# Expert blocks: the gated rows transposed on VectorE instead of TensorE

## What was changed

The four TensorE transposes of g into a PSUM tile GT and the VectorE copy from GT to gT go. VectorE now writes gT from g in SBUF by sixteen transposes, one for each pair of 32-partition groups (r of the input, q of the output). Each one takes 32 partitions x 128 elements: for each of the four k a 32x32 square, of columns q\*128 + 4\*i + k. gT then holds in partition p and plane k column 4\*p + k of g, as before. VectorE waits before the next g until gT is written. The PSUM tile GT and the step "gT" of TensorE go.

```diff
-        GT = ctx.enter_context(nc.psum_tensor("e_GT", [P, 512], F32))
...
-        ype = Steps(sem("e_y_pe_steps"), ["gT", "y0", "y1"])
+        ype = Steps(sem("e_y_pe_steps"), ["y0", "y1"])
...
-            def turn_g(b):
-                eng.wait_ge(*dve.after("g", b))
-                eng.wait_ge(*ydve.after("gT", b - 1))
-                for k in range(KE):
-                    mm = eng.transpose(GT[:, k * P:(k + 1) * P], g[:, k:DE:KE], ident)
-                mm.then_inc(*ype.done("gT"))
...
                 product("h1", b, s, j, place)
-                if not first:
-                    turn_g(b - 1)
                 loaded("w3", b, s, j)
...
             def rest(b, s, j):
-                turn_g(b)
                 second(b, s, j, place_of(b))
...
             def turned(b):
-                eng.wait_ge(*ype.after("gT", b))
+                eng.wait_ge(*dve.after("g", b))
                 eng.wait_ge(*ype.after("y1", b - 1))
-                eng.tensor_copy(gT[:, :, :], GT[:, :].rearrange("p (k t) -> p k t", k=KE)).then_inc(*ydve.done("gT"))
+                for q in range(QUARTERS):
+                    for r in range(QUARTERS):
+                        ins = eng.transpose(gT[q * QUARTER:(q + 1) * QUARTER, :, r * QUARTER:(r + 1) * QUARTER],
+                                            g[r * QUARTER:(r + 1) * QUARTER, q * DE // QUARTERS:(q + 1) * DE // QUARTERS]
+                                            .rearrange("p (i k) -> p k i", k=KE))
+                ins.then_inc(*ydve.done("gT"))
...
                 eng.wait_ge(*pe.after("h3", b))
+                eng.wait_ge(*ydve.after("gT", b - 1))
                 eng.tensor_tensor(g[:, :], a[:, :], H3[:, :], ALU.mult).then_inc(*dve.done("g"))
```

More of the change, by code:

```diff
@@ L37 @@
 BLOCKS = HALF_BLOCKS // 2
+QUARTERS = 4
+QUARTER = P // QUARTERS
 ALPHA = 2.0 ** 0.25
```

## The program it belongs to

```python
def expert_block(args):
    hb, e = args                       # rows of one expert (1024 wide), its number
    return (jax.nn.silu(hb @ w1[e]) * (hb @ w3[e])) @ w2[e]     # 1024 -> 512 -> 1024
```

## The kernel as it stood

| | before |
|---|---|
| time, median of 3 runs | 3702.49 us (3701.44 to 3706.17) |
| span of the profiled execution | 3700.9 us |
| busy over the span: TensorE (PE) / VectorE (DVE) / ScalarE (ACT) | 3555.2 / 1617.1 / 964.3 us |
| expert stage, 2506 to 3592 us: TensorE / VectorE / ScalarE busy | 1071.70 / 129.86 / 83.08 us |
| granted TensorE clock in that stage | 1.00 |
| transposes of g on TensorE (L2968) | 192, median 284 ns each |
| copy of the turned g (L3057) | 48, 692 ns each, first start 2507.5, last 3584.4 |

### One profiled run, no edit

How to read it: one execution, slowest core, us unless ns; L and a number is a source line. 1 busy time by engine, 2 the same in 40 slices (tenths; PEclk the granted TensorE clock), 3 DMA queues, 4 the chain that set the end, 5 groups by cost and what they waited for, 6 DMA issues and landing times. The chain is left out here.

```text
span 3700.9 us, 76830 instructions
## 1 busy us (share of the span) xinstructions
PE 3555.2 (96%) x30173; PEld 2171.1 (59%) x30174; DVE 1617.1 (44%) x3567; ACT 964.3 (26%) x1798; POOL 230.0 (6%) x350
## 2 busy tenths in 40 slices
PE   9999979999999999979999999969999999999998
PEld 5555558989898988855555655543333333333333
DVE  1222226676767676757777435551111111111118
ACT  3333323333333333235555401110000000000003
POOL 0000010000000000011110000000000000000006
PEclk9999999999999999989999999979999999999999
DMA  6222230000000000021011532246667567643437
GB/s 231 77 79 87 81 86 8 11 19 11 19 11 19 11 19 11 14 89 57 13 50 58 183 105 86 98 160 255 249 249 288 206 264 284 266 181 140 161 115 299
DMA packets 146575, 430.56 MB, mean 116 GB/s; under 512 B 30712, under 2 KB 78976, under 8 KB 134016
## 3 DMA queue, kind: packets, MB, share of 16 engines
q1 hardware_dynamic: 127776, 359.27, 26.3%
q0 software_dynamic: 11616, 42.21, 3.2%
q10 hardware_dynamic: 6912, 25.17, 1.8%
HBM read 750.99 MB, written 78.27 MB: 224 GB/s over the span
## 5 line engine op out<-in xcount | busy, mean ns | idle before, releaser
L794 PE MATMUL rp_pa<-r_xT,w_rwkv 128*128 128x128 f32 x3808 | 479.4, 280 | 10.9 <-DMA r_xT<-scratch_xT 10.9
L307 PE MATMUL fp<-f_w,f_xT 128*128 128x411 f32 (+1 forms) x1360 | 483.9, 511 | 2.2 <-ACT f_xT L374 2.2
L794 PEld LDWEIGHTS rp_pa<-r_xT,w_rwkv 128*128 128x128 f32 x3808 | 445.6, 192 | 38.1 <-issue 27.0
L307 PEld LDWEIGHTS fp<-f_w,f_xT 128*128 128x128 f32 x1360 | 253.8, 191 | 199.8 <-issue 197.2
L2960 PE MATMUL e_H<-rows_in,e_xT 128*64 128x512 f32 x768 | 345.3, 603 | 15.0 <-DMA rows_in<-in_moe_w 13.3
L2961 PE MATMUL e_H<-fy,e_xT 128*64 x768 | 345.2, 603 | 0.0
L2979 PE MATMUL e_Y<-e_w,e_gT 128*64 128x512 f32 x768 | 339.8, 595 | 1.0 <-DMA e_w<-in_moe_w 1.0
L2980 PE MATMUL e_Y<-e_w,e_gT 128*64 x768 | 339.8, 595 | 0.0
L2961 PE MATMUL e_H<-e_w,e_xT 128*64 x768 | 339.8, 595 | 0.0
L2960 PE MATMUL e_H<-shared,e_xT 128*64 128x512 f32 x768 | 339.8, 595 | 0.0
L2960 PEld LDWEIGHTS e_H<-rows_in,e_xT 128*64 128x64 f32 x768 | 106.5, 139 | 232.0 <-issue 212.2
(11 more groups left out here) (443 smaller groups left out, 5562.6 us busy)
## 6 DMA issues: line engine op xcount, KB each, us to landing
e_w<-in_moe_w SPq DMA_DIRECT2D x144, 2048.0 KB
fy<-in_moe_w SPq DMA_DIRECT2D x48, 2048.0 KB
rows_in<-in_moe_w SPq DMA_DIRECT2D x48, 2048.0 KB
shared<-in_moe_w SPq DMA_DIRECT2D x48, 2048.0 KB
scratch_ypad<-e_y ACTq DMA_DIRECT2D x48, 512.0 KB, 2.6
scratch_xT<-f_xT SPq DMA_DIRECT2D x17, 512.0 KB, 5.3
r_xT<-scratch_xT SPq DMA_DIRECT2D x17, 512.0 KB, 3.8
scratch_h<-m_h SPq DMA_DIRECT2D x17, 512.0 KB, 2.6
```

Source lines behind the costliest of these rows:

```text
L307: mm = eng.matmul(A[n][:, 0:width], xT[:, t % 2, k, :], w[:, k, CUTS[n]:CUTS[n + 1]], start=(k == 0), stop=(k == KD - 1))
L794: mm = eng.matmul(pre_bank(bank)[:, f * P:(f + 1) * P], w[:, d, (i + f) * P:(i + f + 1) * P], xT[:, slot, d, :], start=(d == 0), stop=(d = ...
```

## Expected

TensorE was taken to bound the expert blocks; 33 us gained, less 3 for the last block and 5 for weight waits, gave 25 us saved and 3,677 us, range 3,668 to 3,692 us.

## Timing with the edit

The kernel now needs 0.64% less time.

The changed kernel takes 3681.09 us (median of 4 runs, 3677.32 to 3684.93) beside 3703.99 us for the kernel before: 22.9 us less, ratio 0.9936, 95% interval 0.9922 to 0.995. It is faster by about 0.6%.

A forecast was written before the change was run, and what follows sets the result against it.

The forecast's parts named there:

- What leaves the block: Between first and third product, TensorE's four transposes go: 0.70 of 0.87 us per block, 33 us over 47 blocks.
- The sixteen transposes stay hidden behind two products: VectorE's new transposes, 3.4 to 5.6 us per block, run beside two TensorE products of about 6.9 us each.
- The loop that would have made the kernel slower: Transposes, copy and output product on one gT buffer: at 1.2 us per transpose, kernel about 3,890 us; slower given 0.06.
- The end of the stage: In the last block nothing runs beside the VectorE transposes: about 2.8 us more, taken as 3 in the sum.
- The waits for weights: Five TensorE waits each grow by the time saved in the block before, plus new waits and slow pairs: 5 us lost.

## Review

### Why the prediction was near the mark, with three of its terms mis-sized

The main cause is TensorE's queue time. TensorE is the engine that sets the length of a block, and with its four transposes of g taken away a block fell from 22.67 to 21.84 us; with TensorE's transposes put back, their result unread, beside the new VectorE ones, blocks went back to 22.67 us and the kernel to 3709.78 us. The forecast of 25 us saved (3,677 us) met 22.9 us (3681.09 us), but its terms of 33 us gained, 3 us for the last block and 5 us for waits were each too small, and the errors offset one another. That the sum came within 2 us is luck: 39.0 us gained, less 8.4 us at the end of the stage and 7.7 us for the waits (by the medians), is 22.9 us, and each term was off by 3 to 6 us.

- *What leaves the block, forecast 0.70 us and 33 us in all: right in kind, too small.* In the kernel before, TensorE stood 0.87 us beyond its pace between a block's first product and its third, around the four transposes. I took it that part of this was the change of product and would stay. In the changed kernel the pairs run on at 0.43 us across that border; 0.83 us per block go, 39.0 us over 47 blocks.
- *The sixteen transposes stay hidden behind two products: right, though each was dearer.* I sized one at 215 ns by a copy of the same shape, 350 ns at worst; it took 402 ns, 6.5 us for sixteen. TensorE has two products of about 6.9 us to run meanwhile and never waited for gT but in the last block. The loop that would have made the kernel slower (sixteen transposes, a copy and an output product, one after the other on the single gT buffer) outlasts a block only beyond about 950 ns each.
- *The end of the stage, where nothing runs beside the last block's transposes, forecast 2.8 us: mis-sized, 8.4 us.* Two things were missing: the dearer transposes (TensorE starts its last product 5.7 us later, which is what the forecast's own sum gives with 402 ns each), and the granted clock, which falls during the wait of 7.4 us, so that the last product takes 2.7 us more (0.72 of full clock in the mean, against 1.00). With two gT buffers and the last transposes started earlier the wait went, the clock stayed at 1.00, and the kernel took 3672.8 us, 8.3 us less.
- *The waits for weights, forecast 5 us: mis-sized, 8 to 13 us.* With the reloads of w1 and w3 cut to one eighth in both kernels the change gave 30.6 us, with full loads 22.9 us. I took the growth of each wait as the time saved in one block, which for the four waits for w1 is 3.3 us; they grew by 8.1 us, from 13.3 to 21.4. The lower clock after a longer wait comes on top, and at two of the four places where TensorE waits the awaited load lands 2.1 and 3.8 us later in its burst of loads, while the DMA engines are full (share 0.99 to 1.00). VectorE's work is not the reason (with TensorE's transposes put back beside VectorE's the waits were 13.2 us, as before), nor is the w3 load behind the awaited one (issued 4.6 us later, the waits stayed at 22.5 us). One w2 load is issued before the awaited load has landed at three of the four places in the changed kernel and at one in the kernel before, which fits the later landings; no run moved it, so what comes in between stays open.

The 30.6 us without the waits are what 39.0 us less the 8.4 us of the stage's end comes to.

### What to carry to other kernels

Where one engine is hardly ever idle in a loop, what leaves its queue is gained, here 0.83 us per block: read it from the distance of starts around the work, less the pace. Then price apart the last pass, where nothing runs beside the moved work and a wait lowers the clock behind it, and the passes that wait for full DMA engines, where a faster engine only waits longer. A second buffer, with the last pass's work issued earlier, can move it beside work that is still running; here that gave another 8.3 us.

### What the runs showed of the hardware

- A VectorE transpose of 32 partitions x 128 float32, read at a stride of four elements, takes 402 ns (380 to 456), while a copy of 32x128 took 215 ns. The Trainium skill (page "Vector Engine (DVE) Microarchitecture Reference", section 3.8, on the reshape front-end) has the transpose pipelined to one element per cycle and lane. An estimate from that figure, taking the copy to go at the same rate, is the copy's 215 ns; the measured 402 ns are nearly double, and the measurement decides. Stride and operation were not separated here.
- Sixteen such instructions turn 128x512 in full, since here the output starts at another group of partitions than the input wherever the two groups differ. The Trainium skill ("VectorE: DVE Perf Modes", section "The three transpose paths") says that one VectorE transpose works on 32x32 blocks only. The kernel keeps to that, with four such blocks in each instruction, and no run here tried a wider one; the trace has 6.5 us for what TensorE's four transposes and VectorE's copy did in 0.75 and 0.69 us.
- 309 us of VectorE transposes in the expert stage, run beside TensorE's old work, left its blocks (22.67 us) and the waits for weights (13.2 beside 13.3 us) as they were.
